# Norm statistics partly summed by VectorE, and other moves, in a two-layer hybrid recurrent step

## The diff under test

For the norms ahead of the FFNs, VectorE adds the 8 tiles of squares into one by 7 additions, and TensorE sums that tile in three pieces of 240, 240 and 64 columns, into the unused ends of banks 0 to 2, between the third and fourth k of the fourth block. For the norms behind the sub-layers, VectorE adds the first 7 tiles by 6 additions while the last products run, and TensorE sums two tiles. The norm ahead of the mixer keeps its 8 tiles. The epsilon goes into the bias of ScalarE's logarithm. The 8 state updates of the sample use 8 banks in place of 4; the merge begins its first pair of blocks after 4 of the 8 updates. ScalarE copies the conv columns from PSUM in place of VectorE. The three orders of interleaving are new.

```diff
-SUMS = (1, 3, 4, 6, 7, 9)
+ADDED_PRE, ADDED_POST = KD - 1, KD - 2
+SUMS = range(1, 7)
 TENSOR_ORDER = (
...
 SCALAR_ORDER = (
...
 VECTOR_ORDER = (
...
+UPDATE_BANKS = (0, 1, 2, 3, 5, 6, 7, 4)
+SPARE = HALF
+WIDE = 512 - SPARE
+SQUARES = (0, slice(0, WIDE)), (1, slice(WIDE, 2 * WIDE)), (2, slice(2 * WIDE, T))
+BETWEEN = 3
...
                 for n, k in enumerate(ks):
+                    if between and n == BETWEEN:
+                        between()
...
-            def eps_first():
-
-                for h in range(2):
-                    pe.matmul(ps[:, 6 + h, 0:HALF], ones, cst[:, EPSROW:EPSROW + 1].to_broadcast([P, HALF]),
-                              start=True, stop=False, skip_group_check=True)
-
             def pre_stats(layer, stage):
                 for k in range(KD):
                     pe.wait_ge(sq_ready, value(pe, layer * (6 * KD) + (stage * KD + k + 1)))
-                    if k == 0:
-                        eps_first()
-                    last = add_squares(sq[:, k, :], stop=(k == KD - 1))
+                    last = add_squares(sq[:, k, :], start=(k == 0), stop=(k == KD - 1))
...
-                        if i is FIRST and m == 0:
-                            eps_first()
-                        if m:
-                            pe.wait_ge(sq_ready, value(pe, layer * (6 * KD) + i * 4 + (stage * KD + m)))
-                            add_squares(sq[:, m - 1, :])
-                    pe.wait_ge(sq_ready, value(pe, layer * (6 * KD) + i * 4 + (stage * KD + 4)))
-                    add_squares(sq[:, 3, :], stop=True).then_inc(sum_ready, 1)
 
                 turn(FIRST)
                 with pe.Fori(1, 2) as i:
                     turn(i)
+                pe.wait_ge(vec_step, layer * VEC_STEPS + STEP_POST[stage // 2] + ADDED_POST)
+                add_squares(sq[:, KD - 2, :], start=True)
+                pe.wait_ge(sq_ready, layer * (6 * KD) + stage * KD + KD)
+                add_squares(sq[:, KD - 1, :], stop=True).then_inc(sum_ready, 1)
...
-                        if i is FIRST and j == 3:
-                            pe.wait_ge(ln_ready, value(pe, layer * 6 + 4 * which + 1))
-                        product(layer, first, i, j, 4, j, KD, h_tiles, ahead=i is FIRST)
+                        product(layer, first, i, j, 4, j, KD, h_tiles, ahead=i is FIRST,
+                                between=all_squares if i is FIRST and j == 3 else None)
+
+                def all_squares():
+                    pe.wait_ge(vec_step, layer * VEC_STEPS + STEP_PRE[which] + ADDED_PRE)
+                    for out, c in SQUARES:
+                        last = pe.matmul(ps[:, out, SPARE:SPARE + c.stop - c.start], ones, xsq[:, KD - 1, c],
+                                         start=True, stop=True, skip_group_check=True)
+                    last.then_inc(sum_ready, 1)
...
-                        pe.wait_ge(sq_ready, value(pe, layer * (6 * KD) + 4 * which * KD + k + 1))
-                        if k == 0:
-                            eps_first()
-                        last = add_squares(xsq[:, k, :], stop=(k == KD - 1))
-                    last.then_inc(sum_ready, 1)
...
-                        elif h == 0 and b >= 4:
-                            pe.wait_ge(g_["sa"], value(pe, step.layer * 7 + b - 3))
-                        last = pe.matmul(ps[:, b % 4, h * P:(h + 1) * P], kd_b[group(b), i, h * P:(h + 1) * P],
+                        elif h == 0 and b == 4:
+                            pe.wait_ge(l_["s"], o + 2)
+                        elif h == 0 and b == 5:
+                            pe.wait_ge(s_["s"], o + 2)
+                        elif h == 0 and b == 7:
+                            pe.wait_ge(n_["ln"], (step.layer + 1) * NORMS)
+                        last = pe.matmul(ps[:, UPDATE_BANKS[b], h * P:(h + 1) * P], kd_b[group(b), i, h * P:(h + 1) * P],
...
-                for e in (g_, l_, s_):
-                    pe.wait_ge(e["s"], layer * STEPS + STEPS + 1)
+                pe.wait_ge(g_["sa"], layer * 7 + 4)
 
                 def merge(i):
                     for u in range(6):
+                        if i is FIRST and u == 1:
+                            for e in (g_, l_, s_):
+                                pe.wait_ge(e["s"], layer * STEPS + STEPS + 1)
...
                         act.activation(s[:, :, 0:3], cs_in[:, bass.ds(i * 4 + (number + j), 1), :, :].rearrange(
                             "p k b c -> p (k b) c"), ACT.Copy)
+                        t = bass.ds(i * 4 + (number + j), 1)
+                        act.activation(cs_p[:, t, :].rearrange("p k c -> p (k c)"), b[:, SEQ - HALF - 3:SEQ - HALF], ACT.Copy)
+                        act.activation(cs_s[:, t, :, :].rearrange("p k b c -> p (k b) c"),
+                                       b[:, SEQ - HALF:HALF].rearrange("p (b s) -> p b s", s=DEC_SEQ)[:, :, DEC_SEQ - 3:], ACT.Copy)
...
+            def add_up(layer, stage, a, step, count):
+
+                for k in range(1, count + 1):
+                    if k == 1:
+                        dve.wait_ge(sq_ready, layer * (6 * KD) + stage * KD + 1)
+                    else:
+                        dve.wait_ge(vec_step, layer * VEC_STEPS + step + k - 1)
+                    dve.wait_ge(sq_ready, layer * (6 * KD) + stage * KD + k + 1)
+                    dve.tensor_tensor(a[:, k, :], a[:, k, :], a[:, k - 1, :], ADD).then_inc(vec_step, 1)
+
             def post_norm(layer, stage, wcol, scale, following=None):
 
                 q = stage // 2
+                add_up(layer, stage, sq, STEP_POST[q], ADDED_POST)
                 dve.wait_ge(rstd_ready, value(dve, layer * 6 + (stage + 1)))
...
                     scaled_low(*following, KD - 1)
+                    add_up(following[0], 4 * following[1], xsq, STEP_PRE[following[1]], ADDED_PRE)
...
-                            if t < CONV - 1:
-                                last.then_inc(tap, 1)
-                        tile = bass.ds(i * 4 + (number + j), 1)
-                        dve.tensor_copy(cs_p[:, tile, :].rearrange("p k c -> p (k c)"), pad[:, j, SEQ:SEQ + 3])
-                        dve.tensor_copy(cs_s[:, tile, :, :].rearrange("p k b c -> p (k b) c"),
-                                        pad[:, j, 3 + SEQ:PADW].rearrange("p (b s) -> p b s", s=3 + DEC_SEQ)
-                                        [:, :, DEC_SEQ:]).then_inc(conv_done, 1)
+                            last.then_inc(tap if t < CONV - 1 else conv_done, 1)
...
-                    dve.tensor_tensor(s, s, ps[:, b % 4, :], ADD).then_inc(g_["s" if b == DEC_BATCH - 1 else "sa"], 1)
+                    dve.tensor_tensor(s, s, ps[:, UPDATE_BANKS[b], :], ADD).then_inc(g_["s" if b == DEC_BATCH - 1 else "sa"], 1)
```

More of the change, by code:

```diff
@@ L45 @@
 ONES = MASK + LEVELS * 128
-TRI_S, REV_S, ROWS, EPSC, EPSROW = ONES + 128, ONES + 160, ONES + 192, ONES + 208, ONES + 209
+TRI_S, REV_S, ROWS, EPSC = ONES + 128, ONES + 160, ONES + 192, ONES + 208
 CAUSAL, CAUSAL_S = ONES + 212, ONES + 340
@@ L76 @@
 SCORES = CHUNKS * (LEVELS + 1) + SAMPLE_LEVELS + 1
-SUMS = (1, 3, 4, 6, 7, 9)
+ADDED_PRE, ADDED_POST = KD - 1, KD - 2
+STEP_PRE = 0, 2 * ADDED_POST + ADDED_PRE + 4 * KD
+STEP_POST = ADDED_PRE, ADDED_PRE + ADDED_POST + 3 * KD, 2 * (ADDED_PRE + ADDED_POST) + 4 * KD
+STEP_NORMED = tuple(n + ADDED_POST for n in STEP_POST)
+STEP_MERGE = STEP_NORMED[0] + KD
+VEC_STEPS = STEP_NORMED[2] + KD
+SUMS = range(1, 7)
 class Step:
@@ L114 @@
 TENSOR_ORDER = (
-    "slngslggsshhsllglgnglglgnlsnglglglglglglhnglngnlglnglglgnnlggslgnlgglslgglsnlhslslglnglgnsnhlhgl"
-    "gnlglnglnnhglnngglnnlsglglgnlglglssglglslsngglgsnglgngnnlnglhnglngnlnsgglglglglgsgsnnnlgslsglglg"
-    "nlggglnglnnngsllgnnglgnlnlnslglglsgsnlsgslsslsgnsgsggngnng")
+    "lsglssgllnslgggglsglglglglsnlglgnlglnglnglgnnnhglglnglgnlsglgnllglglgsslglgslsgnlhglnglnglngngln"
+    "nnglglsggnnnllsglngllglglglshlgslglsgsnnglgnglgngnnlhngnnlggnslgnsglgnlgllglgnsshlglgssgnlglgnlg"
+    "gghlnhngnngllnngllsgnnglglglsnglslslsgnslssnlhsgsgsngngggn")
 SCALAR_ORDER = (
-    "slgsgllllggnllgsllglgglggnsgllnlgggnlngslgnnlsgnlnglgllnllglnglgllgnsgslsgllggglnslsngglnllgglgn"
-    "lgnlnnlggllnnglnlsgngngslglglsglllgsglngggnnllgngnlgsnnlgnlnlsglglnsngnlglsgggsglglsglgsnlgnlgng"
-    "nlggsnllsnlnglgngnlgnlnlgnsglssgglssgsghglhnshlngnhhghshlgshns")
+    "lslgsllsggllgsggglsgllgnglslnllglnggnlngglglgnnlnglnlgglnlnlggllnslgglllglsggglgngllgnnlngnssgll"
+    "gnsnlnsnglggnlnlllgggllllnsggslsgsgllglnlgggnnlgnnglgnnlllglngngnsgnlgsgnsglsggllggllnggnllgsngn"
+    "lgnsglnnllgllgngslngnnsggnlslssggslsglggnlsshghshhhlhhnsnhggns")
 VECTOR_ORDER = (
-    "lslsgsglgssgnllgglgnlglglglglgllnglggnnllglnngnlgnngglsgnlnglglsgglslslggllsllsnsgnglllgglgnglgn"
-    "nnlnglglglnglnnnglgnlglslgssgglllslsgnnglggngngnlngnlglngnnglnglnglsglsslggsglgslgsnlggllgnlgngl"
-    "lnnsngglnglgllggnnlnnnglssslgsgsllssnglssgnshghghnhhhghhng")
+    "llsgslsgglglgsglslgglngllglglnglngngnnlgllglgnlnsgnggllgnlnlgnlglslggslsglgslsglnglllgnggnlgnnng"
```

(33 more changed lines are left out.)

## The computation

```python
def _rmsnorm(x, w):
    xf = x.astype(jnp.float32)
    y = xf * lax.rsqrt(jnp.mean(xf * xf, axis=-1, keepdims=True) + NORM_EPS)
    return (y * w.astype(jnp.float32)).astype(x.dtype)

def _layer(x, state, p):
    f = _swiglu(_rmsnorm(x, p['ffn1_norm_pre']), p['ffn1_w_gate'], p['ffn1_w_up'], p['ffn1_w_down'])
    x = x + (0.5 * _rmsnorm(f, p['ffn1_norm_post'])).astype(x.dtype)
    m, new_state = _token_mixer(_rmsnorm(x, p['mix_norm_pre']), *state, p)
    x = x + _rmsnorm(m, p['mix_norm_post']).astype(x.dtype)
    f = _swiglu(_rmsnorm(x, p['ffn2_norm_pre']), p['ffn2_w_gate'], p['ffn2_w_up'], p['ffn2_w_down'])
    x = x + (0.5 * _rmsnorm(f, p['ffn2_norm_post'])).astype(x.dtype)
    return x, new_state
```

## The kernel as it stood

| what | value |
|---|---|
| time, median of 3 runs | 3413.28 us (3405.16 to 3414.79) |
| the profiled execution, time / span | 3413.56 us / 3411.5 us |
| granted TensorE clock, mean | 0.971 |
| busy PE / DVE / ACT / POOL | 3240.3 / 1270.2 / 768.4 / 1573.0 us |
| chain that ended last | PE 83%, DVE 10%, ACT 3%, issue 2% |
| of that, products (L612, L614, L616) | 24% each |
| of that, sums of squares (L636) | 3% |
| of that, copies of conv columns (L1986) | 1% |
| mixer, layer 0 (710 to 996 us) | PE 247.94 us busy of 286.00 |
| mixer, layer 1 (2420 to 2690 us) | PE 237.38 us busy of 270.00 |
| last copy of conv columns of the first group (L1986, at 552.50 us) | 2.30 us |

### One profiled run, no edit

One profiled execution on the slowest core, in us unless ns is written; L12 is line 12 of the kernel. 1 busy time (PEld: TensorE's weight loads), 2 busy tenths in 40 slices (PEclk: granted clock), 3 DMA queues, 4 the chain that ended last, 5 costly groups with the idle time before them and its releaser, 6 DMA issues.

```text
span 3411.5 us, 67696 instructions
## 1 busy us (share of the span) xinstructions
PE 3240.3 (95%) x27178; PEld 3120.9 (91%) x27178; DVE 1270.2 (37%) x2000; ACT 768.4 (23%) x1439; POOL 1573.0 (46%) x948
## 2 busy tenths in 40 slices
PE   8999989998989999999999999999999899999997
PEld 8999988987769999999899999889877799899997
DVE  3331075647752213330133301735477422233301
ACT  2111033324431122111121111333344311221100
POOL 5665544620026654555545654545100266545653
PEclk9999999999979999999999999999999799999999
DMA  3222222200232221222222222222002322212221
GB/s 133 86 86 84 72 77 74 81 25 2 71 109 89 89 99 56 87 89 82 70 85 89 89 80 64 83 75 86 7 2 71 118 89 91 87 63 89 87 83 63
DMA packets 78590, 261.10 MB, mean 77 GB/s; under 512 B 8640, under 2 KB 10816, under 8 KB 77632
## 3 DMA queue, kind: packets, MB, share of 16 engines
q1 hardware_dynamic: 78112, 257.82, 22.7%
q10 hardware_dynamic: 288, 0.49, 0.1%
HBM read 243.70 MB, written 14.58 MB: 76 GB/s over the span
## 4 chain that ended last, share of the span: by engine, by line
PE 83%; DVE 10%; ACT 3%; issue 2%; POOL 0%; DVEq 0%; DMA 0%; ACTq 0%; SPq 0%; POOLq 0%
PE ps L612 24%; PE ps L614 24%; PE ps L616 24%; PE ps L636 3%; DVE cacc L1980 2%; DVE cs_p L1986 1%; PE ps L763 1%; PE ps L1025 1%; DVE l_att L2239 1%; DVE cacc L1977 1%; PE ps L1268 1%; ACT states L1479 1%; PE ps L969 1%; PE ps L756 0%; DVE s_dd L2320 0%
## 5 line engine op out<-in xcount | busy, mean ns | idle before, releaser
L575 POOL TENSOR_SCALAR wh<-raw 128x1024 fp32r<-128x1024 f32 (+2 forms) x456 | 466.7, 1024 | 1728.4 <-PE ps L616 1192.2
L577 POOL TENSOR_TENSOR wl<-raw,wh 128x1024 fp32r<-128x1024 f32 (+2 forms) x456 | 1047.6, 2297 | 67.2 <-POOL wh L575 0.3
L612 PE MATMUL ps<-hh,wh 128*128 128x272 f32 x4768 | 1001.7, 291 | 69.3 <-DVE states L2179 21.1
L614 PE MATMUL ps<-hl,wh 128*128 128x272 f32 x4768 | 993.8, 289 | 0.0
L616 PE MATMUL ps<-hh,wl 128*128 128x272 f32 x4768 | 988.9, 289 | 0.0
L612 PEld LDWEIGHTS ps<-hh,wh 128*128 128x128 f32 x4768 | 756.3, 190 | 79.1 <-issue 47.3
L614 PEld LDWEIGHTS ps<-hl,wh 128*128 128x128 f32 x4768 | 753.1, 189 | 0.0
L616 PEld LDWEIGHTS ps<-hh,wl 128*128 128x128 f32 x4768 | 753.0, 189 | 0.0
L612 PE MATMUL ps<-ah,wh 128*128 128x272 f32 x1408 | 294.8, 291 | 0.0
L614 PE MATMUL ps<-al,wh 128*128 128x272 f32 x1408 | 290.4, 288 | 0.0
L616 PE MATMUL ps<-ah,wl 128*128 128x272 f32 x1408 | 289.9, 287 | 0.0
(11 more groups left out here) (428 smaller groups left out, 3666.5 us busy)
## 6 DMA issues: line engine op xcount, KB each, us to landing
raw<-in_up SPq DMA_DIRECT2D x176, 512.0 KB, 3.2
raw<-in_win SPq DMA_DIRECT2D x80, 512.0 KB, 3.2
raw<-in_merge SPq DMA_DIRECT2D x96, 384.0 KB, 3.0
raw<-in_down SPq DMA_DIRECT2D x64, 512.0 KB, 3.5
raw<-in_down SPq DMA_DIRECT2D x32, 384.0 KB, 3.1
raw<-in_wout SPq DMA_DIRECT2D x16, 512.0 KB, 3.2
states<-in_in_gdn SPq DMA_DIRECT2D x2, 2048.0 KB, 8.4
proj<-in_in_ssd SPq DMA_DIRECT2D x2, 2048.0 KB, 8.6
```

The source lines that it names most:

```text
L575: pool.tensor_scalar(hi, src, 1.0, 1.0, MULT, MULT).then_inc(hi_done, 1)
L577: pool.tensor_tensor(lo, src, hi.bitcast(F32), SUB).then_inc(lo_done, 1)
L612: pe.matmul(out, high, mh_[:, c], start=a, stop=False)
L614: pe.matmul(out, high, ml_[:, c], start=False, stop=False)
```

## Measured

Run time went down by 2.6%.

| | before | changed |
|---|---|---|
| time, median (lowest to highest) | 3413.27 us (3405.16 to 3414.79) | 3324.51 us (3320.06 to 3327.21) |
| ratio, 95% interval | | 0.9743 (0.9724 to 0.9763) |
| span of the profiled execution | 3411.5 us | 3324.6 us |
| granted TensorE clock, mean | 0.971 | 0.976 |

A forecast was written before the change was run, and what follows sets the result against it. The prediction took TensorE to set the time nearly everywhere. Its terms, 38 + 29 + 1 - 6 + 8 + 4 = 74 us, brought 3413 us to about 3340 us, with a range of 3315 to 3370.

The forecast's parts named there:

- the conv columns: Wait for the last conv tile (16.9 us): loses VectorE's 2.3 us copy, shrinks without vanishing; 4 us gained.
- Price of a norm: TensorE's sums of squares, 0.91 us a tile: 6.4 us per norm behind a sub-layer, 7.3 us ahead of an FFN.
- new waits: Start of each FFN: TensorE waits for VectorE's sum and the later first Silu, 1 to 2 us each, 6 us in all.
- The rival: Follow-up's rival, conv groups: key squares wait for the last tile's copy; 3345 us or more with it back; no chance given.
- Merge start and orders: Mixer and merge: wait for the last state (21.1 us) shrinks, 8 us gained; new orders zero, 10 us either way.
- The contrary case: New orders lengthen the two mixer stretches (286 and 270 us) by 15% with latency-bound waits; time ends near 3425 us.

## Afterwards

### Why the prediction came out as it did

The measured 3324.51 us lies in the range, 15.5 us below the 3340 us that were named. The direction and the main source, the sums of squares in TensorE's line, were right; one term of the sum was far too small, and two were somewhat too large.

- **Main cause.** TensorE bounds this kernel (busy for 95% of the span before), and the matmuls that summed squares stood in its line of products. With only the norms behind the sub-layers put back the changed kernel took 31.7 us more, with only those ahead of the FFNs 20.9 us more: 52.6 of the 88.8 us. VectorE's 36 additions behind the sub-layers fell into 499.9 us in which it waited for ScalarE's squares. The other large part, 28.6 us, came from the conv columns (below).
- **Price of a norm.** The prediction took 0.91 us for a tile and for the epsilon, 38 us for the norms behind the sub-layers and 29 us less 6 us of new waits for those ahead of the FFNs. The first came to 31.7 us, 5.3 us for a norm where 6.4 had been priced; in single FFNs the down products became 5.0 to 6.7 us shorter, the least where the FFN's loop ran at its slowest pace (24.21 us for a turn of four blocks), the most at its fastest (23.89 us). The second came to 20.9 us against 23. The waits that had been foreseen were sized rightly: TensorE waited 5.9 us for the first Silu in the four FFNs, and 0.21 us for VectorE's sum where layer 1 begins. What missed is the first FFN of layer 0, priced like the others: its stretch was 423.8 us with the new norm and 423.1 with the old one. With no sums between its products TensorE waited there for VectorE's low parts (0.78, 0.46 and 1.83 us) and 1.4 us for the first Silu, and its granted clock was 0.50 for 3.4 us behind the waits.
- **The step that failed: the conv columns, 4 us.** These are the last input columns of each conv tile, which are copied to an output. For moving the copies from VectorE to ScalarE the prediction took 2.3 us off the last tile of each layer, as if only the chain behind that tile counted. Moving these copies alone, in the kernel before, gained 29.1 us; putting them back alone in the changed kernel cost 28.6 us. The copies made VectorE the pacer of the conv stretch: busy 6.5 us a tile where TensorE needs 6.0 us a block, so that TensorE finished its blocks and then waited 8.5 us in each layer for the key squares (its own sums of the squared keys, which need the last conv tile). Its granted clock was 0.50 for 10.2 us about each of these waits. Without the copies VectorE is busy 4.95 us a tile in the changed kernel, and both waits vanish. The rival, that the copy behind the last tile delays the squares, fell: with that one copy of each group of four back on VectorE the changed kernel took 3318.49 us, against 3324.51. The prediction had the 16.9 us of that wait before it, and took 4 us of them.
- **Merge start and orders, 8 us and zero.** With the old orders, the four banks and the merge's old wait put back the changed kernel took 6.7 us more, close to the sum of the two terms. Part of that closeness is luck: the intervals of the two kernels overlap, and in the traces the stretches that this part touches differed by 14.8 us, while the FFNs, with nothing changed in them, differed by 7.5 us the other way. Over six traces those stretches, two to a trace, were together 8.6 us shorter on average with the new parts. The wait for the last state shrank by only 4.1 us (21.1 to 17.0), so the 8 us did not all come from there. How much the orders gave and how much the banks was not tried.
- **The contrary case**, new orders that lengthen the mixer by 15%, did not come: its two stretches, from the end of the products ahead of the mixer to the merge's first gate, went from 283.9 and 285.0 us to 279.8 and 278.8 us.

The terms that were too large (67 us for the norms' matmuls less 6 us of waits, against 52.6) and the one that was too small (4 against some 28) partly cancelled; that the total came nearer than its terms is luck. The parts, put back one at a time, add up to 87.9 us. Each run's interval reaches 4 to 7 us to either side, so single terms are known to a few microseconds.

### What to carry to other kernels

Ask of a short operation not how long it is, but whether the engine that runs it is the slower one in its stretch: summed over all tiles it sets the pace, and the price is the whole wait at the end of the stretch, and the lower clock that came with it here. A matmul in a gapless line costs its own time, and an engine that waits anyway can take over its work. Put each part back alone before explaining a sum: here errors of both signs had hidden in a total that looked nearly right.

### What the runs showed of the hardware that was not expected

**A copy of three columns can take 2.4 us.** In the kernel before, the copy of 128 x 3 elements took 0.16 us when GpSimd was idle. Beside one of GpSimd's splits it ended just when the split did. Its timeline, first beside a split, then without one:

```profile
546.02 2.70 POOL L577 TENSOR_TENSOR wl<-raw,wh 128x1024 fp32r<-128x1024 f32 x1
546.39 2.36 DVE L1986 COPY cs_p<-pad 128x3 f32 x1
548.66 0.16 DVE L1987 COPY cs_s<-pad 128x24 f32 x1
```

```profile
622.69 0.16 DVE L1986 COPY cs_p<-pad 128x3 f32 x1
```

The split ends at 548.72 and the copy, begun 0.37 us behind it, at 548.75; the copy of 24 columns that follows took 0.16 us. The same held for the other copies of the first conv stretch, at 2.30 to 2.36 us beside a `wl` and 1.02 or 1.03 us beside a `wh`. The Trainium skill, page "SBUF — State Buffer", section "Who interferes with whom", says that VectorE and GpSimd share a pair of ports, that a copy can be among the operations that take it, and that whichever starts first keeps it for its whole instruction, while the other "fully blocks". By that rule the size of the copy wouldn't matter, and the trace agrees: 2.36 us for three columns. ScalarE's copy of the same columns, from PSUM, took 0.18 us on average.

**The same loop runs at several paces.** In the FFNs a turn of four blocks took 24.11 us in all four FFNs of the kernel before, at a granted clock of 1.00. In the changed kernel it took 24.21 us in three and 23.89 us in one, and in the run with the old orders 24.21, 23.89, 24.00 and 24.00 us, with the same instructions in the loop. A pace holds for a whole FFN. Where no sums stand between the down products it reaches into them too: from their first matmul to the logarithm of the norm behind, 133.66 us at the fastest pace of the changed kernel and 135.52 at the slowest. In the run that put the old sums back between them they took 140.32 and 140.54 us at the same two paces. The paces are steps of about 0.1 us a turn, and what sets them is open. Between the fastest and the slowest an FFN differs by some 5 us (408.5 and 413.3 us for the second FFN of layer 0 in the run with the old orders and in the changed kernel), so a difference of stretches between two traces can hide the price of a norm.
